# Order of six projections and of the decay chain in a gated-delta-rule layer

## The diff under test

The query, key and value projections now come first, then the two halves of the gating unit, then the gate. The convolution reads its taps from the PSUM banks, scaled in place, with its last tap written by ACT. Square sums, cumulative sums, decay rows, turned keys and values and the key-key products become hooks of `ozu`, `ozv` and `odg`. The gating unit's layer norm and product come after the matrix A, ahead of the inverse. The gate's multiplication by its norm gain moves into the inverse's second level on POOL. Some buffers move to the tiles `E` and `PT`. The ACT list is interleaved accordingly:

```diff
             else:
-                for j, n in enumerate(("zu", "zv", "dq", "dk", "dv", "dg")):
-                    cols(units, f"o{n}", I["od_w_in"][0], j * 512, 512, by_columns=n in ("dq", "dk", "dv"))
+                for j, n in ((2, "dq"), (3, "dk"), (4, "dv"), (0, "zu"), (1, "zv"), (5, "dg")):
+                    cols(units, f"o{n}", I["od_w_in"][0], j * 512, 512, by_columns=n in ("dk", "dv"))
...
-            token_major("ozu", x_parts, key="1m", second_half=lambda: turn_h("1m", 1))
-            token_major("ozv", x_parts)
...
+            def square_sums():
+
+                pe.wait_ge(*DV.after("squares"))
+                B.take(pe, "ss", 4)
+                for a in range(8):
+                    for t in range(TT):
+                        c = (a // 4) * 8 + t * 4 + a % 4
+                        m = mm(bank[4][:, c:c + 1], d_sq[:, a, t * P:(t + 1) * P], c_ones[:, 0:1], start=True, stop=True)
+                m.then_inc(full[4], 1)
+                pe.wait_ge(*DV.after("g"))
+                B.take(pe, "gc", 5)
+                for j, c in enumerate((c_cum, c_total, c_chunk0, c_chunk1)):
+                    m = mm(bank[5][:, 8 * j:8 * j + 8], c, small[:, 4, :], start=True, stop=True)
+                m.then_inc(full[5], 1)
+
+            def decay_rows(n, src, step):
+
+                pe.wait_ge(*DV.after(step))
+                for t in range(TT):
+                    B.take(pe, (n, t), 6 + t)
+                    mm(bank[6 + t][:, :], c_ones, src[:, 4 * t:4 * t + 4, :].rearrange("p a b -> p (a b)"),
+                       start=True, stop=True).then_inc(full[6 + t], 1)
+
+            def rows_a():
+                decay_rows("rowa", d_U, "diag_a")
+                token_major_heads("kN", 4, 4)
+
+            def rows_b():
+                decay_rows("rowb", d_T, "diag_b")
+
+            def keys_values():
+                key_products("kk", 4, 4)
+                token_major_heads("vN", 8, 6)
...
+            channel_major("odq", x_parts, key="1m", second_half=lambda: turn_h("1m", 1))
             spread_rstd("1m")
-            for n in ("dq", "dk", "dv"):
...
+            channel_major("odv", x_parts)
+            token_major("ozu", x_parts, after=square_sums)
+            token_major("ozv", x_parts, second_half=rows_a, after=rows_b)
+            token_major("odg", x_parts, after=keys_values)
...
-            pe.wait_ge(*DA.after("silu1"))
-            token_major_heads("kN", 4, 0)
-
+            key_products("kq", 0, 2 - 2 * (index["odg"] % 2))
...
-            remainders("ozu")
+            remainders("odq")
             reciprocal_rms("1m")
-            nc.gpsimd.memset(d_xp[:, :, 0:DN_CONV - 1], 0.0)
-            nc.gpsimd.memset(d_state, 0.0).then_inc(*DP.mark("zero_xp"))
-            remainders("ozv", "odq", "odk")
+            nc.gpsimd.memset(d_state, 0.0).then_inc(*DP.mark("zero_state"))
+            remainders("odk", "odv", "ozu", "ozv", "odg")
...
+                if v == 1:
+                    for t in range(TT):
+                        B.wait_emptied(pool, ("odg", "t", t))
+                        v_ = d_gate[:, t, :].rearrange("p (a b) -> p a b", a=4)
+                        m = tt(v_, v_, dn_g[:, :].rearrange("p (o n) -> p o n", o=1).broadcast_to([P, 4, P]), ALU.mult)
+                    m.then_inc(*DP.mark("gate"))
...
-            first_unit("ozu", "1m")
+            first_unit("odq", "1m")
...
+            def last_tap(j):
+
+                act.wait_ge(*DV.after(f"scaled{j}"))
+                for c in range(4 * j, 4 * j + 4):
+                    b = B.uses[(("odq", "odk", "odv")[j], c % 4 // 2)][0]
+                    m = copy(d_cv[:, c, :], bank[b][:, c % 2 * SEQ:(c % 2 + 1) * SEQ], scale=vecs[:, r_conv + c:r_conv + c + 1])
+                m.then_inc(*DA.mark(f"tap{j}"))
 
             def silu(j):
                 act.wait_ge(*DV.after(f"conv{j}"))
                 v = d_cv[:, 4 * j:4 * j + 4, :]
                 A(v, v, ACT.Silu).then_inc(*DA.mark(f"silu{j}"))
 
-            for j in range(3):
-                round_weights(("odk", "odv", "odg")[j])
-                if j:
-                    silu(j - 1)
-            for t in range(TT):
-                evacuate(("odg", "t", t), d_gate[:, t, :], func=ACT.Silu, scale=rstd[:, t:t + 1])
-            silu(2)
+            def gelu(n, dst):
+                for t in range(TT):
+                    evacuate((f"o{n}", "t", t), dst[:, t, :], func=ACT.Gelu_apprx_tanh, scale=rstd[:, t:t + 1])
+
+            round_weights("odk", 0, HELD)
+            last_tap(0)
+            round_weights("odk", HELD)
+            round_weights("odv", 0, HELD - 1)
+            silu(0)
+            last_tap(1)
...
+            round_weights("odv", HELD - 1)
+            silu(1)
...
+            round_weights("ozu", 0, HELD)
+            last_tap(2)
+            round_weights("ozu", HELD)
+            round_weights("ozv", 0, HELD - 1)
+            silu(2)
...
+            round_weights("ozv", HELD - 1, HELD)
+            gelu("zu", d_zu)
+            round_weights("ozv", HELD)
+            round_weights("odg", 0, HELD - 1)
...
+            round_weights("odg", HELD - 1, HELD)
...
+            round_weights("odg", HELD)
+            gelu("zv", d_zv)
+            for t in range(TT):
+                evacuate(("odg", "t", t), d_gate[:, t, :], func=ACT.Silu, scale=rstd[:, t:t + 1])
...
+            whole_x()
             spread_rstd("1m")
-            whole_x()
-            for t in range(TT):
...
+            def convolution(j):
+
                 for q in range(2):
                     key = (("odq", "odk", "odv")[j], q)
                     b = B.uses[key][0]
                     B.wait_full(dve, key)
-                    tt(d_xp[:, 4 * j + 2 * q:4 * j + 2 * q + 2, DN_CONV - 1:], bank[b][:, :].rearrange("p (a b) -> p a b", a=2),
-                       two(R_b[:, :]), ALU.mult).then_inc(empty[b], 1)
-                drain()
-                w = lambda tap, c: vecs[:, r0 + tap * 12 + c:r0 + tap * 12 + c + 1]
-                for c in range(4 * j, 4 * j + 4):
-                    ts(d_cv[:, c, :], d_xp[:, c, 0:SEQ], w(0, c), None, ALU.mult)
-                for tap in range(1, DN_CONV):
+                    v = bank[b][:, :].rearrange("p (a b) -> p a b", a=2)
+                    m = tt(v, v, two(R_b[:, :]), ALU.mult)
+                m.then_inc(*DV.mark(f"scaled{j}"))
+                dve.wait_ge(*DA.after(f"tap{j}"))
+                for tap in range(DN_CONV - 2, -1, -1):
+                    late = DN_CONV - 1 - tap
+                    for c in range(4 * j, 4 * j + 4):
+                        b = B.uses[(("odq", "odk", "odv")[j], c % 4 // 2)][0]
+                        m = stt(d_cv[:, c, late:], bank[b][:, c % 2 * SEQ:(c % 2 + 1) * SEQ - late], tap_weight(tap, c),
+                                d_cv[:, c, late:], ALU.mult, ALU.add)
+                        if tap == 0 and c % 2:
+                            m.then_inc(empty[b], 1)
                     drain()
-                    for c in range(4 * j, 4 * j + 4):
-                        m = stt(d_cv[:, c, :], d_xp[:, c, tap:tap + SEQ], w(tap, c), d_cv[:, c, :], ALU.mult, ALU.add)
-                m.then_inc(*DV.mark(f"conv{j}"))
-
-            B.wait_full(dve, "wsT")
-            dve.wait_ge(params_loaded, PARAMS * 16)
-            tt(d_wsT, bank[5][:, :].rearrange("p (a b) -> p a b", a=4),
-               c_upper.rearrange("p (o n) -> p o n", o=1).broadcast_to([P, 4, P]), ALU.mult).then_inc(empty[5], 1)
-            dve.wait_ge(*sgu_pool.after("rstd"))
-            for t in range(TT):
-                ts(d_zv[:, t, :], d_zv[:, t, :], mv[:, t, 0:1], mv[:, t, 1:2], ALU.subtract, ALU.mult)
-            for v, op in ((d_lng, ALU.mult), (d_lnb, ALU.add)):
-                drain()
-                for t in range(TT):
-                    m = tt(d_zv[:, t, :], d_zv[:, t, :], v, op)
-            m.then_inc(*DV.mark("vn"))
-
-            B.wait_emptied(dve, ("ozu", "t", 1))
-            dve.wait_ge(table_saved, 16)
-            b0 = ROWS["sgu_b"][0]
-            for t in range(TT):
-                B.wait_full(dve, ("sgu", t))
-                for g in range(SGU_G):
-                    m = stt(xs[:, t, g * P:(g + 1) * P], bank[6 + t][:, g * P:(g + 1) * P], vecs[:, b0 + g:b0 + g + 1],
-                            d_zu[:, t, g * P:(g + 1) * P], ALU.add, ALU.mult)
-                m.then_inc(empty[6 + t], 1)
-            dve.wait_ge(*DA.after("silu1"))
-            tt(d_sq, d_cv[:, 0:8, :], d_cv[:, 0:8, :], ALU.mult).then_inc(*DV.mark("squares"))
+                nc.vector.tensor_copy(small[:, 22, 0:1], small[:, 15, 0:1]).then_inc(*DV.mark(f"conv{j}"))
+
+            convolution(0)
+            convolution(1)
...
+            convolution(2)
...
+            for t in range(TT):
+                B.wait_emptied(dve, ("ozv", "t", t))
+                nc.vector.bn_stats(stats[:, t, :], d_zv[:, t, :])
+            drain()
+            for t in range(TT):
```

(138 more changed lines are left out.)

9 lines of the change are left out of this document (removed).

## The program it belongs to

```python
        else:
            proj = xn @ od_w_in[i]
            z, qkv, gate, b_raw, a_raw = jnp.split(proj, OD_SPLITS, axis=-1)
            c_out = spatial_gating(jax.nn.gelu(z), sgu_ln_g[i], sgu_ln_b[i], sgu_w[i], sgu_b[i])
            d_out = gated_deltanet(qkv, gate, b_raw, a_raw, dn_conv[i], dn_a_log[i],
                                   dn_dt_bias[i], dn_norm_g[i])
            mix = jnp.concatenate([c_out, d_out], axis=-1) @ od_w_out[i]
...
def spatial_gating(z, ln_g, ln_b, w_s, b_s):
    B, S, _ = z.shape
    u, v = jnp.split(z, 2, axis=-1)
    vf = v.astype(jnp.float32)
    mu = jnp.mean(vf, axis=-1, keepdims=True)
    var = jnp.mean(jnp.square(vf - mu), axis=-1, keepdims=True)
    vn = ((vf - mu) * lax.rsqrt(var + EPS) * ln_g + ln_b).astype(z.dtype)
    vn = vn.reshape(B, S // SGU_CHUNK, SGU_CHUNK, SGU_GROUPS, SGU_GROUP)
    causal = jnp.tril(jnp.ones((SGU_CHUNK, SGU_CHUNK), dtype=bool))
    w = jnp.where(causal[None], w_s, 0)
    s = jnp.einsum('gts,bnsgc->bntgc', w, vn) + b_s.T[None, None, :, :, None]
    return u * s.reshape(B, S, SGU_WIDTH)
...
def gated_deltanet(qkv, gate, b_raw, a_raw, conv_w, a_log, dt_bias, norm_g):
    B, S, _ = qkv.shape
    dt = qkv.dtype
    qkv = jax.nn.silu(causal_dwconv(qkv, conv_w))
    q, k, v = jnp.split(qkv, 3, axis=-1)
    q = l2norm(split_heads(q, DN_HEADS, DN_HEAD_DIM).astype(jnp.float32)) * DN_HEAD_DIM ** -0.5
    k = l2norm(split_heads(k, DN_HEADS, DN_HEAD_DIM).astype(jnp.float32))
    v = split_heads(v, DN_HEADS, DN_HEAD_DIM).astype(jnp.float32)
    beta = jax.nn.sigmoid(b_raw.astype(jnp.float32)).transpose(0, 2, 1)
    g = (-jnp.exp(a_log.astype(jnp.float32))
         * jax.nn.softplus(a_raw.astype(jnp.float32) + dt_bias.astype(jnp.float32))).transpose(0, 2, 1)
    o = chunked_gated_delta_rule(q, k, v, g, beta)
    o = o * lax.rsqrt(jnp.mean(o * o, axis=-1, keepdims=True) + EPS) * norm_g.astype(jnp.float32)
    o = o.transpose(0, 2, 1, 3) * jax.nn.silu(gate.astype(jnp.float32).reshape(B, S, DN_HEADS, DN_HEAD_DIM))
    return o.reshape(B, S, DN_WIDTH).astype(dt)

```

## Where the time went without the edit

| what | before |
|---|---|
| median of 3 runs | 2140.92 us |
| profiled execution, its own time | 2139.99 us |
| its span, first to last instruction | 2137.9 us |
| PE busy, share of the span | 2042.9 us, 96% |
| POOL busy | 1624.0 us, 76% |
| ACT busy | 1070.5 us, 50% |
| DVE (VectorE) busy | 825.0 us, 39% |
| mean granted TensorE clock | 0.986 of full |

### One profiled run, no edit

The page is one execution under the profiler, slowest core; times in us unless marked ns, Lnnn a source line. Parts: engine busy times, 40 slices in busy tenths (PEclk is TensorE's granted clock), DMA queues, the critical chain, the costliest instruction groups (busy, mean ns, idle before and its releaser), DMA issues. The chain is left out here.

```text
span 2137.9 us, 33319 instructions
## 1 busy us (share of the span) xinstructions
PE 2042.9 (96%) x13064; PEld 1794.0 (84%) x13064; DVE 825.0 (39%) x1779; ACT 1070.5 (50%) x2073; POOL 1624.0 (76%) x1292
## 2 busy tenths in 40 slices
PE   8899999997889999999999989999999999899998
PEld 7688999896779899898778857998897788679996
DVE  4432465066541366254323173331341303643321
ACT  3344566453235466544454585544444554765443
POOL 6395898893368588999789617898897797268887
PEclk9899999997999999999999999999999999999999
DMA  8653555561035377555445614555554457235553
GB/s 292 119 178 119 171 184 178 185 198 66 1 118 178 100 245 220 185 177 188 138 148 191 219 41 138 178 183 181 174 192 158 134 185 227 73 108 180 186 178 108
DMA packets 244496, 343.19 MB, mean 161 GB/s; under 512 B 8787, under 2 KB 173747, under 8 KB 244213
## 3 DMA queue, kind: packets, MB, share of 16 engines
q1 hardware_dynamic: 232344, 331.35, 47.1%
q10 hardware_dynamic: 11997, 9.72, 2.4%
HBM read 336.85 MB, written 4.19 MB: 160 GB/s over the span
## 5 line engine op out<-in xcount | busy, mean ns | idle before, releaser
L1452 POOL TENSOR_TENSOR w_lo<-ring,w_hi 128x512 fp32r<-128x512 f32 (+1 forms) x1216 | 1578.8, 1314 | 422.0 <-ACT w_hi L1544 376.6
L1544 ACT ACTIVATE w_hi<-ring 128x512 fp32r<-128x512 f32 (+1 forms) x1216 | 759.0, 630 | 826.8 <-PE bank L755 341.1
L755 PE MATMUL bank<-x_hi,w_hi 128*128 128x256 f32 x2144 | 609.6, 284 | 3.7 <-POOL w_lo L1452 2.9
L758 PE MATMUL bank<-x_lo,w_hi 128*128 128x256 f32 x2144 | 607.2, 283 | 0.0
L759 PE MATMUL bank<-x_hi,w_lo 128*128 128x256 f32 x2144 | 607.1, 283 | 0.0
L755 PEld LDWEIGHTS bank<-x_hi,w_hi 128*128 128x128 f32 x2144 | 412.0, 192 | 7.1 <-POOL w_lo L1452 3.4
L758 PEld LDWEIGHTS bank<-x_lo,w_hi 128*128 128x128 f32 x2144 | 412.2, 192 | 0.3
L759 PEld LDWEIGHTS bank<-x_hi,w_lo 128*128 128x128 f32 x2144 | 412.0, 192 | 0.0
L782 PE MATMUL bank<-w_hi,x_hi 128*128 128x512 f32 (+1 forms) x752 | 302.8, 403 | 21.4 <-POOL w_lo L1452 15.7
L786 PE MATMUL bank<-w_hi,x_lo 128*128 128x512 f32 (+1 forms) x752 | 293.7, 391 | 0.0
L785 PE MATMUL bank<-w_lo,x_hi 128*128 128x512 f32 (+1 forms) x752 | 293.3, 390 | 0.0
(11 more groups left out here) (299 smaller groups left out, 2050.4 us busy)
## 6 DMA issues: line engine op xcount, KB each, us to landing
ring<-in_w_in SPq DMA_DIRECT2D x74, 1024.0 KB, 5.1
ring<-in_ffn_w_up SPq DMA_DIRECT2D x44, 1024.0 KB, 5.1
ring<-in_w_ffn_in SPq DMA_DIRECT2D x44, 1024.0 KB, 5.1
ring<-in_ffn_w_down SPq DMA_DIRECT2D x20, 1024.0 KB, 5.0
ring<-in_w_ffn_out SPq DMA_DIRECT2D x20, 1024.0 KB, 4.9
ring<-in_xattn_wkv SPq DMA_DIRECT2D x16, 1024.0 KB, 5.2
ring<-in_w_o_ret SPq DMA_DIRECT2D x16, 1024.0 KB, 4.8
ring<-in_od_w_in SPq DMA_DIRECT2D x12, 1024.0 KB, 5.2
```

Source lines behind the costliest of these rows:

```text
L755: m = mm(out_, view(w_hi)[:, k, :], x_hi[:, 4 * kh + k, :], start=start, stop=False)
L758: mm(out_, view(w_hi)[:, k, :], x_lo[:, 4 * kh + k, :], start=False, stop=False)
L1452: tt(view(w_lo), src, view(w_hi), ALU.subtract).then_inc(w_lo_ready, 1)
L1544: return A(o, i_, ACT.Copy, **kw)
```

## Expected

TensorE was taken as the limit in the projections, followed by a serial stretch of small handoffs between engines. 27 us leaving that stretch, less 10 for hooks and 6 for stalls, gave 11 off 2140.92: 2130 us, range 2116 to 2143.

## Measured

About level: a run takes 0.25% less time than it did.

The changed kernel takes 2137.64 us against 2144.24 us for the kernel before (medians of 20 runs each): ratio 0.9975, 95% interval 0.9966 to 0.9984, or about 5 us. It is faster, by half of what was forecast. The profiled execution has a span of 2133.5 us where the kernel before had 2137.9.

A forecast was written before the change was run, and what follows sets the result against it.

The forecast's parts named there:

- The stated reason: Between gate evacuation and the inverse's first turning of B: nearly all of the 43 us serial chain moves under the projections.
- gets no slower: VectorE's convolution: 12 taps of SBUF data took 14.21 us, and it gives up that source; no time was entered.
- The 27 us that leave the serial stretch: Between gate evacuation and the inverse's first turning of B: of 43 us, 16 were estimated to stay and 27 to leave.
- The 10 us for the hooks: Inside the projections: square sums (about 3.3 us at full clock), key turns, decay rows and key products lengthen them by 10 us.
- The 6 us for stalls: Inside the projections: ScalarE's waits for scaled banks, softplus and logarithms delay the rounding; 6 us put on stalls.
- The tail: Between last projection and inverse: gating unit's statistics, norm and matmuls, query products, last scaling of A; 16 us.
- The way to the slower side: Inside the projections: five or six ScalarE waits starve the rounding 5 us each, TensorE's clock falls; 2146 us, chance slower 0.11.

## Review

### Why the prediction was half right

**Direction and main cause.** Forecast was 2130 us from 2140.92, 11 us less; measured are about 5 us less (ratio 0.9975, 0.9966 to 0.9984), with a median of 2137.64 us. The stated reason was that the decay chain would hide under the projections. The runs show a source that is enough by itself. The kernel before with only its convolution changed (its taps read from PSUM, one of the four written by ScalarE, and the SiLU operations placed to suit) has the ratio 0.9971 (0.9959 to 0.9983), as much as the whole change. So the convolution alone suffices for the measured gain. The order with its hooks (work that TensorE does inside a projection, ahead of one of its pieces) added nothing measurable to it, for the reasons below. With all hooks put behind the projections and the gating unit's norm ahead of the decay chain the ratio is 0.9939 (0.9926 to 0.9952), so the change as it stands leaves about 8 us unclaimed that the new order could give. What the order is worth with the old convolution was not run.

**Two steps failed.** The first is the sentence that the convolution "gets no slower". It put at nothing what became the main term. Taps with both tensors in SBUF took 863 ns on average (1.18 us for those of the queries), with one in PSUM 475 ns, at the same work. The Trainium skill, "SBUF — State Buffer", section "SBUF: two separate sides", says that VectorE with two SBUF inputs and GpSimd with one lock each other out of a shared port pair; the trace agrees with it: the same 12 taps took 14.21 us for the queries, where GpSimd was busy nearly all the time, and 5.16 us for the values, where it was idle. Besides, 11.2 us of first multiplications left VectorE. In the kernel before VectorE came out of its last convolution at 504.4 us, 2.7 us behind the last projection, and TensorE then waited 5.62 us for the norm of the gating unit, which VectorE does next. That this is the wait which the convolution shortens is argued from these rows, since the run with the convolution alone left no trace to compare.

By itself this error would have made the kernel faster than forecast. What made it slower than forecast is the second failed step: the sum took the serial stretch as won once its work was moved, and priced hooks and stalls at 10 + 6 us where they took 16.1 + 8.7.

**The 27 us that leave the serial stretch.** The stretch from the last projection to the inverse's first turning shrank from 42.8 to 9.9 us, by 33. But it was a poor measure: 26 of the 43 us were TensorE's own work, which moved into the projections and had to be paid there. What is won is less idle time, 13.43 us instead of 16.95, and a shorter time for the same matmuls, 21.3 us instead of 25.9, at a higher granted clock (0.68 before; 0.75 over the sums, 0.50 over the first decay rows, 1.00 over the key products after). That the clock is the reason is argued from these rows; no run holds it fixed.

**The 10 us for the hooks** (square sums, key turns, decay rows, key products) were 16.1 us. The square sums were estimated at 3.3 us by halving their low-clock time and took 4.14. The decay rows' first four matmuls, to which TensorE came from a pause of 4.83 us, took 3.78 us where the second four took 1.88. With fifteen of the sixteen square-sum matmuls (32 in the trace) left out the kernel was 6.6 us faster (0.9944, 0.9929 to 0.9959), and the hook 4.7 us shorter: this work is paid for inside a projection as outside. Whether it costs more than its busy time lies within the intervals.

**The 6 us for stalls** of TensorE inside the projections were 8.7 us in three waits, not five or six of one size. The cause was named rightly: ScalarE's chains stand in the path of the rounding. The largest, 4.83 us, is the reverse effect: the roundings stand in the path of the chain. The cumulative sums were ready at 482.2 us and taken at 491.45, behind four roundings and a SiLU.

**The tail**, what stays between the last projection and the inverse, was estimated at 16 us and was 9.9, yet about half of it was a wait that could have been avoided: 4.73 us for the norm, which VectorE did behind the matrix A. With GELU, statistics and norm moved ahead, hooks kept, the wait went and the ratio was 0.9948 (0.9929 to 0.9967).

**What was missing from the sum.** From the first turning of B to the inverse's first subtraction it took 7.61 us before and 9.64 after. The granted clock in these stretches was 1.00 before and 0.66 after, and eight matmuls that took 1.06 us there took 1.91. The 4.73 us wait for the norm is not the reason: with the norm early it is gone, and the same step still took 9.73 us. What both have in common is a pause ahead of the level's products (2.88 and 3.13 us in one piece, 1.75 before), while VectorE still adds the gating unit's product (2.35 us in the changed kernel) before it takes the turned B. The clock as the cause of these 2.0 us is argued, not shown. Moving GpSimd's gate multiplication out of that level gained nothing (0.9972, 0.9959 to 0.9985).

By the two profiles: 33 - 16.1 - 8.7 - 1.1 (rest of the projections' growth) - 2.0 = 5 us, against 27 - 10 - 6 = 11 in the forecast. The tail's error of 6 us and the hooks' error of 6 cancel, which is luck; the stalls and the two terms that were missing make the shortfall of 6. The way to the slower side, five waits of 5 us, didn't come about.

**What stays open.** Whether the hooks' position costs anything by itself: early norm with hooks (0.9948) and hooks outside (0.9939) overlap. Nor is it shown that the gains of taps and order add up, or how the gain of the convolution divides between the memory of its taps and the work that ScalarE took over. With only the sums inside and the norm behind the diagonals, the ratio was 0.9961 (0.9947 to 0.9975), less than the estimate; ScalarE's chain then starved two pieces (2.80 and 2.87 us).

### What to carry to other kernels

Before work is moved under a stage that TensorE already fills, split the serial stretch into TensorE's work and its idle time. The work must be paid again where it goes, at whatever clock is granted there (here 21.3 us instead of 25.9), and the idle time is won only if the wait does not come along (here 13.43 of 16.95 us did). An engine's in-order list ties both ways: a chain that stands among paced roundings starts only when they let it, however early its input is ready. And try the small part alone first: here a change of the convolution alone was worth as much as the whole rearrangement.

### What was not expected of the hardware

- A multiply-add of 128x256 on VectorE cost between 0.43 us (12 in 5.16 us, with GpSimd idle) and 1.18 us (12 in 14.21 us, with GpSimd busy) out of SBUF, and 0.475 us with one operand in PSUM beside a busy GpSimd (9.54 of the 9.8 us from 439.2 to 449.0 in the changed kernel).
- Each `ACT_TABLE_LOAD` took 1.28 us, and in ScalarE's chain from 491.6 to 494.4 us the next function followed within 0.02 us; the Trainium skill, "ScalarE: Activation LUTs", section "What ACT_TABLE_LOAD costs", has about 1.28 us for the load, which agrees, and a drain of about 1.38 us behind it, which does not show in this case.
- The same four decay-row matmuls took 3.78 us behind a pause of 4.83 us and 1.88 without one, at a granted clock of 0.50 (1.2 GHz) from 497.2 to 502.4 us and 1.00 (2.4 GHz) from 505.5 to 507.4.
